# A dense visit behind the transposes of v and k moves between the two products of the second inverse level

## The edit

One due time of the nine is taken out of each pair's list, 1.15 hops (behind `tv` and `kb1`, which are due at 1.0, and ahead of `l1` at 2.0), and 6.6 hops is put in (behind `nt` at 6.0 and the second `sa` at 6.5, ahead of `z` at 7.0).

```diff
-FILL = ((0.4, 1.15, 2.4, 3.6, 4.6, 5.8, 7.6, 8.6, 9.5), (0.4, 1.15, 2.4, 3.6, 4.6, 5.8, 7.6, 8.6, 9.5))
+FILL = ((0.4, 2.4, 3.6, 4.6, 5.8, 6.6, 7.6, 8.6, 9.5), (0.4, 2.4, 3.6, 4.6, 5.8, 6.6, 7.6, 8.6, 9.5))
```

## What the kernel has to compute

```python
h = rmsnorm(x, norm1_g)
proj = h @ w_in
...
def step(S, inp):
    r_t, w_t, k_t, v_t, kk_t, a_t = inp
    sa = jnp.einsum('bhij,bhj->bhi', S, -kk_t)
    S = (S * w_t[:, :, None, :] + sa[..., None] * (kk_t * a_t)[:, :, None, :]
         + v_t[..., None] * k_t[:, :, None, :])
    return S, jnp.einsum('bhij,bhj->bhi', S, r_t)
```

## Where the time went without the edit

| | us |
|---|---|
| median of 3 runs | 981.48 (980.5 to 982.44) |
| profiled execution | 981.39 |
| its span, on core 7, the slowest | 979.6 |
| TensorE busy in the span | 889.2 |
| the ten pairs 1 to 10, from 107.19 to 430.86 | 323.67 |

### Profiler output for the unedited kernel

The page is one execution under the profiler, slowest core; times in us unless marked ns, Lnnn a source line. Parts: engine busy times, 40 slices in busy tenths (PEclk is TensorE's granted clock), DMA queues, the critical chain, the costliest instruction groups (busy, mean ns, idle before and its releaser), DMA issues.

```text
span 979.6 us, 38027 instructions; the slowest of 8 cores (966.9 to 979.6 us)
## 1 busy us (share of the span) xinstructions
PE 889.2 (91%) x17317; PEld 813.2 (83%) x17317; DVE 629.9 (64%) x1143; ACT 521.6 (53%) x935; POOL 256.9 (26%) x248
## 2 busy tenths in 40 slices
PE   1979999999999999978999997978989999999996
PEld 0868888888888888877888876867788899999996
DVE  5665567656656676575676766666478767777443
ACT  5554565654555556645556463736455555555441
POOL 0122212221223123221313131300004155555431
PEclk9989999998999999978999998989899999999999
DMA  8210100101001001012323321112137545555661
GB/s 267 64 45 3 46 4 4 47 4 33 18 3 46 4 4 63 3 48 70 101 78 105 94 77 46 46 51 65 53 116 265 185 151 189 179 192 168 184 179 52
DMA packets 30880, 82.13 MB, mean 84 GB/s; under 512 B 3584, under 2 KB 13696, under 8 KB 30592
## 3 DMA queue, kind: packets, MB, share of 16 engines
q1 hardware_dynamic: 30720, 79.70, 26.1%
HBM read 77.98 MB, written 1.80 MB: 81 GB/s over the span
## 4 chain that ended last, share of the span: by engine, by line
PE 65%; DVE 16%; ACT 11%; issue 4%; DMA 2%; POOL 0%; DVEq 0%; SPq 0%; ACTq 0%
PE PS L814 43%; PE PS L847 3%; ACT L1096 3%; PE PS L857 2%; PE PS L839 2%; DMA xr<-xpre 2%; ACT wh L1119 2%; ACT nn L1204 2%; DVE wl L1504 2%; PE PS L890 1%; DVE pack L1738 1%; DVE cc__80 L1675 1%; DVE xr L1507 1%; PE PS L1043 1%; PE PS L1024 1%
## 5 line engine op out<-in xcount | busy, mean ns | idle before, releaser
L1119 ACT ACTIVATE wh<-raw 128x1024 fp32r<-128x1024 f32 (+1 forms) x120 | 125.4, 1046 | 130.1 <-PE PS L814 127.1
L814 PE MATMUL PS<-hh,pw_hi 128*128 128x260 f32 x504 | 159.9, 317 | 10.0 <-DVE hl L1528 6.1
L814 PE MATMUL PS<-hl,pw_hi 128*128 128x260 f32 x504 | 145.5, 289 | 0.6 <-issue 0.6
L814 PE MATMUL PS<-hh,pw_lo 128*128 128x260 f32 x504 | 145.5, 289 | 0.0
L1504 DVE TENSOR_TENSOR wl<-raw,wh 128x1024 fp32r<-128x1024 f32 (+1 forms) x86 | 108.2, 1259 | 53.1 <-ACT wh L1119 52.6
L814 PEld LDWEIGHTS PS<-hh,pw_hi 128*128 128x128 f32 x504 | 97.8, 194 | 18.1 <-issue 9.7
L814 PE MATMUL PS<-h2h,wh 128*128 128x260 f32 x352 | 100.2, 285 | 2.2 <-DVE h2l L1647 2.2
L814 PEld LDWEIGHTS PS<-hl,pw_hi 128*128 128x128 f32 x504 | 98.2, 195 | 2.9 <-issue 2.9
L814 PE MATMUL PS<-h2l,wh 128*128 128x260 f32 x352 | 99.9, 284 | 0.0
L814 PE MATMUL PS<-h2h,wl 128*128 128x260 f32 x352 | 99.8, 283 | 0.0
L814 PEld LDWEIGHTS PS<-hh,pw_lo 128*128 128x128 f32 x504 | 98.1, 195 | 0.7 <-issue 0.7
(11 more groups left out here) (248 smaller groups left out, 2206.2 us busy)
## 6 DMA issues: line engine op xcount, KB each, us to landing
raw<-w SPq DMA_DIRECT2D x96, 512.0 KB, 3.7
raw<-w_down SPq DMA_DIRECT2D x16, 512.0 KB, 4.1
xr<-xpre SPq DMA_DIRECT2D x7, 1040.0 KB, 7.0
pw_raw<-w SPq DMA_DIRECT2D x9, 512.0 KB, 14.2
raw<-w_down SPq DMA_DIRECT2D x8, 384.0 KB, 4.0
xff<-xfull SPq DMA_DIRECT2D x1, 1424.0 KB, 8.2
xres<-xfull SPq DMA_DIRECT2D x1, 1040.0 KB, 8.3
y<-xres SPq DMA_DIRECT2D x8, 130.0 KB, 1.9
```

The costliest lines, as they stand in the source:

```text
L814: mm = pe.matmul(PS[:, b, 0:n], wt, mov[:, kk_, c0:c0 + n], start=starts and a == 0, stop=stops and a == 2)
L1119: act.activation(wh[i][:, 0:n], raw[raw_buf[u]][:, 0:n], ACT.Copy).then_inc(hi_done, 1)
```

## Measured

Faster: a run takes 0.92% less time than it did.

| | before | after |
|---|---|---|
| median of the runs taken together, us | 981.96 (980.5 to 982.53) | 970.04 (969.6 to 974.77) |
| ratio, with its 95% interval | | 0.9908 (0.9891 to 0.9925) |
| profiled execution, its slowest core | 981.39, core 7 | 969.82, core 0 |
| first `xv` of pair 1 on that core | 107.19 | 103.41 |
| the ten pairs 1 to 10 on that core | 323.67 | 316.02 |

The change makes the kernel 0.9% faster: 970.0 us, 3.2 above the predicted 966.8 and inside the range. On the slowest cores 3.8 us are won ahead of pair 1 and 7.65 in the ten pairs; the rest is the same within 0.2.

A forecast was written before the change was run, and what follows sets the result against it. TensorE, busy 91% of the span, was taken as the bound, so its idle time and lower clock could be won: -4.5 - 5.8 - 1.8 - 2.5 = -14.6 from 981.4 gives 966.8 us, range 959 to 977.

The forecast's parts named there:

- Issue idle: TensorE idle with nothing to wait for, pairs 1 to 10: four of five places gone, -4.5 us (0 to -6.0).
- The half on `z` and `ud`: Issue idle at and behind `z`, 5.5 of 6.0 us: the moved visit cuts the dense stretch, four of five places go.
- one may come back where `xv`, `u` and `lk` are dense: One of the five issue idles at and behind `z` may return at these 128 matmuls; 1.5 us left in all.
- the prediction's own mark: Sign of being wrong: issue idle of 4 us or more elsewhere in pairs 1 to 10.
- the first rival: Holes stay or move to other dense stretches, and the clock falls as before: 977.1 us; chance 16%.
- The clock: Pairs 4 and 10 regain the full clock level if the holes go: -5.8 us (0 to -5.8).
- Waits on other engines: Pairs 1 to 10: `l1` +2.0, `l2` -1.8, `w` and `e` -2.0, `l4`, `za` and `tv` 0; sum -1.8 us.
- Taking `l4`'s wait for the lerp's: `l4`'s wait for `p3` comes from a lerp ahead of `y8`; both go from odd to even pairs: 0.
- The start: Ahead of pair 1: first elementwise step 2.0 earlier, `kn` some 0.5, `za` waits less: -2.5 us (0 to -4.57).
- The slower rival: Copies and scans behind the transposes become the bound, from some 1.5 us new waiting per pair: 992 us; chance 9%.

The follow-up runs named there:

- the runs with one list each: Kernel before with the changed list in even pairs only: 974.8 us, ratio 0.9908; in odd pairs only: 976.6 us, ratio 0.9948.
- the 14 executions: The 14 profiled executions of this study, of the kernel before, the changed kernel and the follow-up runs; medians from 963.21 to 992.89 us.
- the run with the lerp later: Changed kernel with one lerp in each even pair due 1.2 units later, behind `y8` and `p3` on VectorE: 965.4 us, ratio 0.9843.
- the run with the old one: Changed kernel with block 0's visits on the list of before, pairs 1 to 10 on the changed one: 973.07 us, ratio 0.9913.

## Afterwards

### Why the prediction held, and where it did not

The sum was -14.6; the profiled executions differ by 11.6. By its terms, slowest core against slowest core:

- **Issue idle, forecast -4.5, measured -1.0** (6.0 to 5.0; -2.9 in the mean of the cores). This is the step that failed. The half on `z` and `ud` was right: 5.5 us went to 0.5 (0.3 of it at `ud`), and the runs with one list each show that the visit between the products does it. What was wrong is "one may come back where `xv`, `u` and `lk` are dense". 1.7 stand there, in pair 8, but this hole was in the kernel before too, on another core, and that it fell on the slowest core is chance; 2.8 came at `l2`, for which no step had a price. I took the holes for a property of the stretch with the most instructions; they belong to blocks of 256, which fall anywhere, and one that is asked for during a load is late even where the work is less dense. The visit that was taken away had covered that. The change leaves the DMAs as they were, and I stopped there, though the load lies just where the visit had been. By the prediction's own mark, 4 us or more of issue idle elsewhere (it is 4.5), the second half of the first rival came in part.
- **The clock, forecast -5.8, measured about -4.1.** Pairs 4 and 10 regained the full level, as forecast. Pair 8 lost it behind the new hole: 34.38 less 30.97 and less the hole of 1.7 is 1.7 us. That the lower clock goes with the holes was right; its size hung on the first step, and on the core. In the 14 executions, on all cores, all 70 stretches at the lower level in pairs 1 to 10 begin within an issue hole of 1.06 us or more, or up to 1.7 us behind it. But 113 of the 183 holes of 1 us or more have none: before, with holes of the same size, cores 0, 1, 3 and 4 kept the full level in all ten pairs. So the 5.8 was the price of core 7; what decides between two such holes stays open.
- **Waits on other engines, forecast -1.8, measured about -1.9.** The list went from 8.2 to 4.3: `l2`'s 2.0 and the 2.0 of `w` and `e` are gone, and `l4`'s went to the even pairs with 1.9. `l1`'s wait is too short for the list but for 0.2 in pair 10; in pair 6 the way from `tv` to `l1` shrank from 2.80 to 1.50, where a visit takes 1.4 to 1.6, so 0.1 to 0.3 in each pair, some 2 in all. Taking `l4`'s wait for the lerp's was right, as the run with the lerp later shows.
- **The start, forecast -2.5, measured -2.7** in the mean of the cores, and shown to hang on block 0's list by the run with the old one. Of the 3.8 between the slowest cores 1.1 is chance, as they are two different cores. The step was right too: the first elementwise step (line 1658) follows the end of ScalarE's by 0.8 us in the rows below, where it was 2.95 before (54.75 less 51.80).

```profile
48.62 0.72 ACT L1204 ACTIVATE nn<-nn,bias 128x512 f32<-128x512 f32 x1
50.13 0.68 DVE L1658 TENSOR_TENSOR kk__82<-kk__82,nn 128x512 f32<-128x512 f32 x1
```

The four measured terms on the slowest core (1.0 + 4.1 + 1.9 + 3.8) leave 0.8 of 11.6 unassigned. The slower rival did not come: `l2` waits for no copy or scan, `l4` waits 0.4 in every other pair, far from 1.5 in each.

### What to carry to other kernels

Number the instructions of the engine that bounds the kernel, with its waits and its weight loads, and see where an idle time without a cause falls modulo 256. Here a block whose instructions passed in 2 us made the engine wait, and a piece of long work in that block cured it; a large load made the same hole in a block that took 4 us, and cutting the load into four parts with time between them brought 1.2 to 3.1 us down to 0.4 or less. Before a long piece of work is moved, ask what it covered at its old place, transfers included, even those that the change does not touch.

### What was not expected of the hardware

- The late block costs about the same everywhere: of the 459 holes 449 end 2.2 to 3.0 us behind the start of their packet, and the latest 3.6. With hole and all, the blocks that end at `ud` of pairs 2 and 10 of the kernel before took 3.1 to 3.8 us from their first instruction to the first of the next.
- Not every fast block has a hole: one in pair 1 of the kernel before passes in 1.7 us on all cores without one. The packet of the block behind it came early, on core 7 at 128.26, a microsecond before the fast block's first instruction executed (129.22). What decides when a fetch is asked for stays open, as does the late packet of pair 8: 2.3 us behind on core 0 of the changed kernel, with no load running, and 0.6 to 1.2 on the other seven.
- The idle time of 1.3 us at `l3` of pair 12 is in every run and on every core, 1.32 to 1.34, at place 140 of 256. With 128 or 64 instructions more ahead it stays at the same instruction, then at place 12 or 204. So it is no block's beginning, and its cause was not tried.
- 128 waiting instructions at the head of TensorE's program, all met by the time of its first matmul otherwise, moved that matmul from 14.5 to 16.4 us to 24 to 26; 64 moved it to 17 to 19. The trace has them 0.11 us apart, from 11.72 on in the run with 128 (core 1).
